# Attention at six slots a head, later steps behind it, and the dots' h1 in PSUM

## What was changed

The attention's units stand 6 slots apart instead of 4, and the merge, projection, norm, key scores and both top-k runs move to later slots; LEAD goes from 64 to 40. The dots read h1 from a PSUM tile `h1_ps`, copied from SBUF once a tile of tokens. That tile takes the banks of `fB`: in all groups but the first the transposed probabilities now go into `fA`, where the scores are as well, with a wait before the next scores, and the merge, the projection and h1's transposes use `mB` (the two halves m0, m1) where they used `fB`.

```diff
@@ -37,7 +37,7 @@
 STEPS = TILES * SLOTS
 BATCH = 8
 AHEAD = 12
-LEAD = 64
+LEAD = 40
 PAIRS = PH // 2
 PSLOTS = SLOTS // PAIRS
 NU = NV = 6
@@ -49,14 +49,14 @@
 NEG = -3.0e38
 
 
-A0, A_PERIOD = 0, 4
-M0, M_PERIOD = 72, 6
-O0 = 120
-L0 = 136
-K0, K_PERIOD = 148, 4
+A0, A_PERIOD = 0, 6
+M0, M_PERIOD = 99, 6
+O0 = 147
+L0 = 163
+K0, K_PERIOD = 175, 4
 
 T0, T_PERIOD = K0 + 2 * K_PERIOD + 1, 2 * K_PERIOD
-R0, R_PERIOD = 27, 12
+R0, R_PERIOD = 46, 16
 IDS = 3
 HAND1 = SLOTS - AHEAD - LEAD
 HAND0 = STEPS - AHEAD - LEAD
@@ -173,9 +173,15 @@
             return ctx.enter_context(nc.psum_tensor(name, [P, n], fp32))
 
         acc = ps("acc", D)
-        fA, fB = ps("fA", 1024), ps("fB", 1024)
-        m0, m1 = ps("m0", 512), ps("m1", 512)
-        banks = (fA[:, 0:512], fA[:, 512:1024], fB[:, 0:512], fB[:, 512:1024])
+        fA, h1_ps, mB = ps("fA", 1024), ps("h1_ps", D), ps("mB", 1024)
+        m0, m1 = mB[:, 0:512], mB[:, 512:1024]
+        banks = (fA[:, 0:512], fA[:, 512:1024], h1_ps[:, 0:512], h1_ps[:, 512:1024])
+        fbanks = (fA[:, 0:512], fA[:, 512:1024], m0, m1)
+
+
+        def turned(g):
+
+            return h1_ps if isinstance(g, int) and g == 0 else fA
 
         cos_part, sin_part = acc[:, 0:512], acc[:, 512:1024]
 
@@ -479,6 +485,8 @@
                         if u == 0:
                             if positive(g * TILES):
                                 pe.wait_ge(h1T_sb, g * TILES)
+                        if u > 0 and turned(g) is fA:
+                            pe.wait_ge(probsT_sb, g * TILES * H + u)
                         for half in range(2):
                             last = mm(fA[:, half * 512:(half + 1) * 512], qT_g[0:QK, h, tok(qt)],
                                       KT[0:QK, h, half * 512:(half + 1) * 512], start=True, stop=True)
@@ -488,7 +496,7 @@
                         if positive(g * TILES * H + u):
                             pe.wait_ge(probsT_sb, g * TILES * H + u)
                         for k in range(TT):
-                            last = tr(fB[:, tok(k)], probs[:, tok(k)])
+                            last = tr(turned(g)[:, tok(k)], probs[:, tok(k)])
                         last.then_inc(probsT_ps, 1)
                     if m == a + 9:
                         pe.wait_ge(probsT_sb, g * TILES * H + u + 1)
@@ -509,7 +517,7 @@
 
                 for dc in range(KD):
                     a = M0 + M_PERIOD * dc
-                    gb, yb = banks[dc % 2], banks[2 + dc % 2]
+                    gb, yb = fbanks[dc % 2], fbanks[2 + dc % 2]
                     for j in range(2):
                         if m == a + 2 * j:
                             if dc == 0 and j == 0:
@@ -543,7 +551,7 @@
                         w = chunk(g, WO0 + k)
                         for t in range(TILES):
                             for half in range(2):
-                                last = mm(banks[2 * t + half], mT[:, k, tok(t)], w[:, half * 512:(half + 1) * 512],
+                                last = mm(fbanks[2 * t + half], mT[:, k, tok(t)], w[:, half * 512:(half + 1) * 512],
                                           start=k == 0, stop=k == KD - 1)
                         last.then_inc(w_free, 1)
 
@@ -551,7 +559,7 @@
                     if m == L0 + 4 + 4 * t:
                         pe.wait_ge(h1_done, g * TILES + t + 1)
                         for k in range(KD):
-                            last = tr((fA, fB)[t][:, tok(k)], h1_front[:, t, tok(k)])
+                            last = tr((fA, mB)[t][:, tok(k)], h1_front[:, t, tok(k)])
                         last.then_inc(h1T_ps, 1)
 
                 for qc in range(2 * PH):
@@ -765,7 +773,7 @@
                         dve.wait_ge(probsT_ps, g * TILES * H + u + 1)
                         if positive(g * TILES * H + u):
                             dve.wait_ge(pv_ps, g * TILES * H + u)
-                        v.tensor_copy(probsT, fB[:, :]).then_inc(probsT_sb, 1)
+                        v.tensor_copy(probsT, turned(g)[:, :]).then_inc(probsT_sb, 1)
                     if h == H - 1 and m == a + 10:
                         dve.wait_ge(pv_ps, g * TILES * H + u + 1)
                         if positive(g * TILES + qt):
@@ -781,7 +789,7 @@
                         dve.wait_ge(gates_sb, g * KD + dc + 1)
                         dve.wait_ge(w_free, used(g, WM0 + 3 * dc + 2))
                         v.tensor_tensor(prod[:, :, :].rearrange("p a b -> p (a b)"),
-                                        sg[:, :, :].rearrange("p a b -> p (a b)"), banks[2 + dc % 2], ALU.mult)
+                                        sg[:, :, :].rearrange("p a b -> p (a b)"), fbanks[2 + dc % 2], ALU.mult)
                         dve.drain()
                         v.tensor_tensor(mT[:, dc, :], prod[:, 0, :], prod[:, 1, :], ALU.add).then_inc(m_done, 1)
                         dve.drain()
@@ -790,7 +798,7 @@
                         if t == 0:
                             dve.wait_ge(w_free, used(g, WP0 - 1))
                             dve.wait_ge(hres_in, 16 * (g + 1))
-                        v.tensor_tensor(h1_front[:, t, :], h1_front[:, t, :], (fA, fB)[t][:, :], ALU.add)
+                        v.tensor_tensor(h1_front[:, t, :], h1_front[:, t, :], (fA, mB)[t][:, :], ALU.add)
                         dve.drain()
                         stats(1, h1_front[:, t, :], var1)
                     if m == L0 + 4 * t + 2:
@@ -867,9 +875,13 @@
                 g, i = slot_of(g, i)
                 t = i // SLOTS
                 dve.wait_ge(u_in[ring(g, i, NU)], landed(g, i, NU))
+                if i % SLOTS == 0:
+                    dve.drain()
+                    v.tensor_copy(h1_ps[:, :], h1_peer[:, t, :])
+                    dve.drain()
                 row = u_rows[:, ring(g, i, NU), :]
                 b = i // BATCH % 2
-                v.tensor_tensor_reduce(out=row, in0=row, in1=h1_peer[:, t, :], scale=1.0, scalar=0.0, op0=ALU.mult,
+                v.tensor_tensor_reduce(out=row, in0=row, in1=h1_ps[:, :], scale=1.0, scalar=0.0, op0=ALU.mult,
                                        op1=ALU.add, accum_out=dots[:, b, i % BATCH:i % BATCH + 1]).then_inc(u_free, 1)
 
             def coefs(g, k):
@@ -1044,7 +1056,7 @@
                         if positive(g * KD + dc):
                             act.wait_ge(m_done, g * KD + dc)
                         for j in range(2):
-                            last = s.activation(sg[:, j, :], banks[dc % 2][:, j * GROUP:(j + 1) * GROUP], ACT.Sigmoid,
+                            last = s.activation(sg[:, j, :], fbanks[dc % 2][:, j * GROUP:(j + 1) * GROUP], ACT.Sigmoid,
                                                 bias=bg[:, j, dc:dc + 1])
                         last.then_inc(gates_sb, 1)
                 if m == HAND1 + 2:
@@ -1058,7 +1070,7 @@
                         s.activation(sd[:, 1, 1:2], sd[:, 1, 0:1], ACT.Sqrt).then_inc(std1, 1)
                     if m == L0 + 4 * t + 6:
                         act.wait_ge(h1T_ps, g * TILES + t + 1)
-                        s.activation(hT_g[:, :, tok(t)], (fA, fB)[t][:, :].rearrange("p (k t) -> p k t", k=KD),
+                        s.activation(hT_g[:, :, tok(t)], (fA, mB)[t][:, :].rearrange("p (k t) -> p k t", k=KD),
                                      ACT.Copy).then_inc(h1T_sb, 1)
                 for qc in range(2 * PH):
                     a = K0 + K_PERIOD * qc
```

## The program it belongs to

```python
h = layer_norm(x)
c_q, c_kv, k_r, z, gates = split(h @ w_in + b_in)
y_a = softmax_attention(c_q, c_kv, k_r) @ w_o_attn     # 8 heads, 1024 keys
y_f = fft2(z).real @ w_fourier
h = layer_norm(ALPHA * h + (sigmoid(g0) * y_a + sigmoid(g1) * y_f) @ w_out + b_out)
q = h @ w_q                                            # 8 heads, 2 halves of 128
sv, si = top_k(einsum(q, keys), 16)                    # 128 keys a half
cv, ci = top_k(sv[0][:, None] + sv[1][None, :], 16)    # 16 of 256 pairs
expert = ia * 128 + ib; gate = softmax(cv)             # 8 x 16 = 128 experts a token
a = gelu(sum(h * w_u[expert], -1)) * gate
y = sum(a * w_v[expert])
out = layer_norm(ALPHA * h + y)
```

## The kernel as it stood

| what | value |
|---|---|
| median of 3 runs | 3830.39 us (3818.69 to 3840.86) |
| the profiled execution's own time | 3843.41 us |
| its span in the trace | 3841.6 us |
| TensorE busy | 2765.0 us (72%) |
| VectorE busy | 2215.1 us (58%) |
| ScalarE busy | 1595.3 us (42%) |
| GpSimd busy | 2336.4 us (61%) |
| granted TensorE clock, mean | 0.801 of full speed |
| DMA, packets of the gathers | 74.7% of 16 engines' span |

### Profiler output for the unedited kernel

The page is one execution under the profiler, slowest core; times in us unless marked ns, Lnnn a source line. Parts: engine busy times, 40 slices in busy tenths (PEclk is TensorE's granted clock), DMA queues, the critical chain, the costliest instruction groups (busy, mean ns, idle before and its releaser), DMA issues.

```text
span 3841.6 us, 40818 instructions
## 1 busy us (share of the span) xinstructions
PE 2765.0 (72%) x14008; PEld 2217.7 (58%) x14008; DVE 2215.1 (58%) x5004; ACT 1595.3 (42%) x1836; POOL 2336.4 (61%) x2075
## 2 busy tenths in 40 slices
PE   6999966577788666678787766578886765555555
PEld 3456755456676655467675665467775654444444
DVE  5143067357756576467665675467665784467643
ACT  1121014345444444455454444454544443444434
POOL 4000028766667777766567767665676787777775
PEclk9999987687899887687898886787898885665656
DMA  4235459988999999988999999988999999999998
GB/s 170 80 110 174 149 183 360 340 328 315 331 400 400 381 372 345 352 320 315 342 402 382 375 362 342 340 328 307 366 393 397 386 359 362 352 353 336 342 370 300
DMA packets 350432, 1240.83 MB, mean 323 GB/s; under 512 B 38480, under 2 KB 46160, under 8 KB 349712
## 3 DMA queue, kind: packets, MB, share of 16 engines
q0 software_dynamic: 294912, 1073.87, 74.7%
q1 hardware_dynamic: 34096, 117.94, 8.5%
q10 hardware_dynamic: 21216, 46.40, 3.4%
HBM read 1222.33 MB, written 15.73 MB: 322 GB/s over the span
## 4 chain that ended last, share of the span: by engine, by line
PE 35%; POOL 16%; issue 13%; another core or an unknown queue 10%; ACT 8%; DVE 8%; DMA 6%; DVEq 3%; SPq 0%; ACTq 0%; POOLq 0%
PE acc L600 12%; POOL rows L319 8%; POOL rows L310 7%; ACT av L1099 6%; DMA rows<-in_peer_v,ids_peer 5%; PE fA L523 4%; PE m L499 3%; PE m L567 3%; PE fA L483 2%; PE fB L535 2%; DVE rows L872 2%; PE fB L341 2%; PE m L371 2%; PE acc L589 1%
## 5 line engine op out<-in xcount | busy, mean ns | idle before, releaser
L600 PE MATMUL acc<-ident,av 128*128 128x128 f32 x8192 | 1415.7, 334 | 940.3 <-ACT av L1099 544.1
L600 PEld LDWEIGHTS acc<-ident,av 128*128 128x128 f32 x8192 | 1192.6, 174 | 1177.9 <-ACT av L1099 649.0
L310 POOL DMA_INDIRECT rows<-in_peer_u,ids_peer x1024 | 1140.9, 1114 | 905.8 <-DVE ids_peer L852 341.6
L1099 ACT ACTIVATE av<-rows,coef 128x1024 f32<-128x1024 f32 x1024 | 1158.8, 1145 | 1283.3 <-remote 400.2
L872 DVE CUSTOM_DVE_ANT_0 rows<-rows,hh 128x1024 f32<-128x1024 f32 x1024 | 1233.2, 1222 | 575.5 <-DMA rows<-in_peer_u,ids_peer 473.5
L319 POOL DMA_INDIRECT rows<-in_peer_v,ids_peer x1024 | 1147.5, 1121 | 436.9 <-issue 289.8
L567 PE MATMUL m<-hT_g,wring 128*128 128x256 f32 x1024 | 253.7, 405 | 1.1 <-ACT hT_g L1061 1.1
L523 PE MATMUL fA<-hT_g,wring 128*128 128x256 f32 x1024 | 236.7, 385 | 2.9 <-issue 2.6
L567 PEld LDWEIGHTS m<-hT_g,wring 128*128 128x128 f32 x1024 | 207.4, 208 | 30.8 <-ACT hT_g L1061 1.5
L523 PEld LDWEIGHTS fA<-hT_g,wring 128*128 128x128 f32 x1024 | 193.8, 194 | 30.5 <-issue 5.9
L768 DVE COPY S<-fB 128x1024 f32<-128x1024 f32 x64 | 78.3, 1223 | 167.1 <-PE fB L341 86.3
(11 more groups left out here) (153 smaller groups left out, 2242.5 us busy)
## 6 DMA issues: line engine op xcount, KB each, us to landing
wring<-in_wstream SPq DMA_DIRECT2D x192, 512.0 KB
ln<-in_dft_seq ACTq DMA_DIRECT2D x32, 512.0 KB, 3.4
rows<-in_peer_u,ids_peer POOLq DMA_INDIRECT x1024
rows<-in_peer_v,ids_peer POOLq DMA_INDIRECT x1024
hT_g<-in_x SPq DMA_DIRECT2D x8, 512.0 KB, 3.6
hres_spill<-KT ACTq DMA_DIRECT2D x8, 512.0 KB, 2.7
hT_spill<-rows ACTq DMA_DIRECT2D x1, 4096.0 KB, 11.1
wring<-in_wstream SPq DMA_DIRECT2D x16, 256.0 KB
```

Of the source, the lines that this page charges most:

```text
L310: pool.indirect_dma_start(u_rows[:, ring(g, i, NU), :], None, peer_u, bass.IndirectOffsetOnAxis(ap=ids_peer[:, t, s:s + 1], axis=0)).then_ ...
L600: last = mm(acc[:, tok(k)], av[:, i % NAV, tok(k)], ident[:, :], is_transpose=True, start=i % SLOTS == 0 and k % 4 == 0, stop=i % SLOTS == ...
L1099: s.activation(av[:, i % NAV, :], v_rows[:, ring(g, i, NV), :], ACT.Copy, scale=coef[:, b, i % BATCH:i % BATCH + 1]).then_inc(scaled, 1)
```

## Forecast, written ahead of the run

Once the first gathers start, the prediction took the kernel to be paced by how densely the DMA engines are fed with expert rows. Sum: 3830 - 32 = 3798 us, range 3735 to 3850 us.

## Measured

The edit cost 2.6% of the run time.

The changed kernel takes 3932.72 us (median of 10 runs, 3923.8 to 3953.12) where the one before took 3831.04 us (10 runs, 3818.69 to 3849.82): a ratio of 1.0263, 95% interval 1.024 to 1.0287. It is slower by about 102 us; 3798 us was forecast. The profiled execution has a span of 3939.8 us.

The account below looks back on a forecast made before the run.

Parts of the forecast that it names:

- Spreading the attention over six slots: In three attention stretches (675 us), DMA share rising from about 0.90 to 0.97 would return 49 us; 32 us counted.
- The smaller lead: Moves 24 slots from behind the first top-k to the tail, about 2.9 us each at either place; counted as nothing.
- The dot takes 1222 ns: On VectorE, a dot already takes as long as a same-size copy reading PSUM, so its time should stay.
- the eight copies of h1 (10 us): Copies of h1 into PSUM add 8 x 1.22 = 10 us on an engine that is not full.
- The strongest way to slower: TensorE waits for VectorE's copy from shared fA; all 48 on the path, with no spreading gain: 59 us, 3889 us.

## Review

### Why the prediction was wrong

The main cause of the measured slowdown is the dots' operand in PSUM. With the dots reading SBUF again, without the eight copies into PSUM and with all else as changed, the kernel took 3791 us instead of 3933 us, 142 us less. The cost is not on VectorE. A dot that reads both operands from SBUF holds GpSimd up: in the kernel before, a gather with a dot beside it takes some 1200 ns in the mean and one without some 957 ns, and in the changed kernel some 940 and 960 ns. The Trainium skill says so in "GPSIMD Engine Reference", section "8. Key points": GpSimd shares its SBUF interfaces with VectorE and contends with instructions that have two SBUF inputs; the traces agree, by these four numbers.

So the change freed GpSimd, and that was the harm. Its gathers now leave 1.24 us apart in unbroken runs (mean 5.7 gathers with less than 1.45 us between their starts, 3.1 before), while the fastest stretch before served one in 2.87/2 = 1.44 us. TensorE's count of freed buffers then comes late more often, in one stretch of the tail by 11 us: 323 of 874 recorded counts come over 1 us behind the modelled end of their transposes, 199 of 826 before. The two buffers between ScalarE and TensorE then hold ScalarE up (685 us for a releaser that the profile can't name and that is such a count each time, 400 before), ScalarE holds the gathers of peer_v up (422 us, 147 before), and the DMA share of the tail falls from 0.96 to 0.91. With the PSUM dots kept and fills on GpSimd that put the gathers 1.56 us apart, 1 count of 869 was late and the kernel took 3839 us, 94 us less than the change on the same chip. "Perfetto Trace Analysis" of the Trainium skill, section "Tensor Engine Instruction (MATMUL, LD_WEIGHTS)", says that TensorE's end in a profile is computed and that the semaphore follows only when PSUM has acknowledged the writes; the counts in these traces agree that the two can lie apart, here by 11 us. Why gathers in close order hold TensorE's counts back no run here shows, and of the 142 us these 94 are what the pace was shown to give back: at 1.56 us a gather GpSimd's own issue fills 3195 of the 3267 us from its first gather to its last, so the rest stays open.

Point by point:

- *Spreading the attention over six slots gives back 32 us of the 49 us that a fuller DMA could.* Right in its direction and a little small, as far as the runs part it: the new places alone, the smaller lead among them, took 3785 us against 3834 us, 1.2% or 46 us by the ratio. The mechanism shows too. The DMA share of the attention stretches rose from 0.89 to 0.91 before to 0.93 to 0.94, and GpSimd's wait for dots in the whole span fell from 281 to 185 us.
- *The smaller lead counts nothing.* It was not run alone; it is in the 46 us.
- *The dot takes 1222 ns, as long as a PSUM copy of its size, so it should stay as it is, and the eight copies of h1 (10 us) count nothing.* This is the step that failed. The dot did stay (1214 ns); the step priced a moved operand on the engine that reads it alone and left out the engine that shared the memory's interface. GpSimd's gathers stood in the page before at means of 1114 and 1121 ns where the median of one was some 940 ns in the trace, a sign that something held some of them; the forecast did not ask what. The term was put at zero and measures 142 us, the copies included.
- *The strongest way to slower is the wait for the copy out of the tile that scores and transposed probabilities share, 59 us.* It is not what happened: at six slots that wait is 22 us in the trace, and the runs with and without sharing, both with SBUF dots, are 3791 and 3785 us, inside each other's intervals. At four slots a head, with PSUM dots, it was 211 us and the kernel took 4119 us; that the wider spacing is what makes the shared tile harmless is likely, but not shown, since no run shared it at four slots with SBUF dots.

### What to carry to other kernels

When an operand moves to another memory, ask which other engine shared the port that it leaves, and what that engine will do when it runs free; here a freed GpSimd lost more than it gave. Where an engine feeds a queue, compare its pace with the rate at which the queue served, and time a slower issue as well as a faster one. The pace repaired the loss here and no more: the best times, 3785 and 3791 us, came with the operand left in SBUF and no fills. A change of several parts should be timed in parts: here one was worth -1.2% and another +3.6% (1.0263/0.9904), and the sum hid the gain.

### What the runs showed of the hardware

- In these traces TensorE's completion counts come as much as 11 us after the modelled ends, while those of VectorE and ScalarE are recorded about 0.01 us after theirs (median and 9 of 10, on the dots' and the scaling's counts). How many of TensorE's are late changed with how closely GpSimd issued indirect gathers: 323 of 874 at 1.24 us, 329 of 857 at 1.39 us (but 1002 us late in sum and not 1229), 1 of 869 at 1.56 us.
- In the change half of the 323 late counts come about 1.8 us or more after the end of the last gather, though gathers fill 58% of the stretch from the first to the last of them. This does not show that a pause of GpSimd lets the counts go: GpSimd itself stands still when ScalarE waits long for such a count.
- One fill of 128x16 ahead of each gather, 128 ns, cost no spacing (1.25 us against 1.24), since it fits in the 0.30 us that lies between two gathers.
